# Attention passes of a streaming encoder: where in a pass ScalarE and GpSimd split the next q and a tile of w_out

### Which function is being tuned?

```python
logits = jnp.einsum('bthgd,btkhd->bthgk', qg, kg) * (HEAD_DIM ** -0.5)
logits = jnp.where(valid[:, :, None, None, :], logits, neg)
p = jax.nn.softmax(logits, axis=-1)
o = jnp.einsum('bthgk,btkhd->bthgd', p, vg)
...
yb = rms_norm(ob, g_b) * jax.nn.silu(zb)
y = jnp.concatenate([ya, yb], axis=-1) @ w_out
x_out = x + gate[:, None] * y
```

### What was edited?

Two helper functions say at which head the splits stand, and both ScalarE's and GpSimd's lists use them. For the first pass nothing moves. For every later pass the split of the next q (`q_hi` on ScalarE, `q_lo` on GpSimd) moves from behind the fourth exponential to behind the second, and the split of a `w_out` tile (`woa_hi`, `woa_lo`) from behind the fourth to behind the third. The same instructions run; the loads and SyncE's list are as they were.

```diff
+def next_q_at(n):
+
+    return n % GROUP == (GROUP - 1 if n < GROUP else 1) and n // GROUP + 1 < len(PASSES)
+
+
+def wo_tile_at(n):
+
+    k = n // GROUP - WO_PASS
+    return k if n % GROUP == 2 and 0 <= k < KT else None
...
             for kind, n in attention_order():
                 if kind == "head":
-                    p_ = n // GROUP
-                    if n % GROUP == GROUP - 1 and p_ + 1 < len(PASSES):
-                        split_q(p_ + 1)
-                    k = p_ - WO_PASS
-                    if n % GROUP == GROUP - 1 and 0 <= k < KT:
+                    if next_q_at(n):
+                        split_q(n // GROUP + 1)
+                    k = wo_tile_at(n)
+                    if k is not None:
                         pool.wait_ge(wo_hi_done, k + 1)
...
                 nc.scalar.activation(w, w, ACT.Exp, bias=small[0:rows_, 0, n % 8:n % 8 + 1], scale=-1.0,
                                      accum_out=small[0:rows_, 2, n % 8:n % 8 + 1]).then_inc(exp_done, 1)
-                p_ = n // GROUP
-                if n % GROUP == GROUP - 1 and p_ + 1 < len(PASSES):
-                    split_q(p_ + 1)
-                k = p_ - WO_PASS
-                if n % GROUP == GROUP - 1 and 0 <= k < KT:
+                if next_q_at(n):
+                    split_q(n // GROUP + 1)
+                k = wo_tile_at(n)
+                if k is not None:
                     act.wait_ge(wo_in[k % 2], 16 * (k // 2 + 1))
```

### What does the profiler show before the change?

How to read it: one execution, slowest core, us unless ns; L and a number is a source line. 1 busy time by engine, 2 the same in 40 slices (tenths; PEclk the granted TensorE clock), 3 DMA queues, 4 the chain that set the end, 5 groups by cost and what they waited for, 6 DMA issues and landing times.

```text
span 1100.3 us, 15848 instructions
## 1 busy us (share of the span) xinstructions
PE 1011.0 (92%) x5658; PEld 901.0 (82%) x5658; DVE 764.7 (70%) x1679; ACT 503.7 (46%) x845; POOL 389.7 (35%) x247
## 2 busy tenths in 40 slices
PE   6989898999999999999999984988899699999995
PEld 3679767999989999999999983666777578888873
DVE  1577698999994269999999994656676436543345
ACT  4433366412223677777763224666767424111111
POOL 0122366411212255555556541234332323222120
PEclk9989999999999999999999997999999899999998
DMA  9612001222324122222225222333332327232221
GB/s 295 206 43 68 20 1 41 80 79 79 115 68 120 43 82 83 82 83 83 82 62 175 80 83 95 84 92 96 97 97 74 99 59 239 73 119 87 77 67 57
DMA packets 128284, 100.79 MB, mean 92 GB/s; under 512 B 12177, under 2 KB 119201, under 8 KB 128225
## 3 DMA queue, kind: packets, MB, share of 16 engines
q1 hardware_dynamic: 128224, 100.04, 30.9%
HBM read 74.04 MB, written 25.99 MB: 91 GB/s over the span
## 4 chain that ended last, share of the span: by engine, by line
PE 72%; DVE 12%; issue 6%; ACT 5%; DMA 2%; SPq 1%; POOL 1%; ACTq 0%; DVEq 0%
PE ps L590 21%; PE ps L591 21%; PE ps L592 21%; PE ps L1765 2%; PE ps L1495 2%; DMA q_raw<-q_scratch 1%; PE ps L1480 1%; DVE tie_rank L2117 1%; PE ps L1590 1%; DVE bias L2048 1%; DVE tie_eq L2120 1%; PE ps L1658 1%; PE ps L1591 1%; DVE scores L2112 1%; DVE pt_lo L2257 1%
## 5 line engine op out<-in xcount | busy, mean ns | idle before, releaser
L590 PE MATMUL ps<-h_hi,w_hi 128*128 128x364 f32 (+1 forms) x984 | 325.7, 331 | 4.8 <-DVE h_lo L1951 4.1
L591 PE MATMUL ps<-h_lo,w_hi 128*128 128x364 f32 (+1 forms) x984 | 324.5, 330 | 0.0
L592 PE MATMUL ps<-h_hi,w_lo 128*128 128x364 f32 (+1 forms) x984 | 324.3, 330 | 0.0
L909 POOL TENSOR_TENSOR w_lo<-w_raw,w_hi 128x1024 fp32r<-128x1024 f32 (+1 forms) x41 | 101.2, 2468 | 309.3 <-ACT w_hi L1102 239.4
L2048 DVE TENSOR_SCALAR_CACHE_REDUCE bias<-scores,thr,pick 128x1024 bf16<-128x1024 f32 (+6 forms) x217 | 210.5, 970 | 0.0
L590 PEld LDWEIGHTS ps<-h_hi,w_hi 128*128 128x128 f32 (+1 forms) x984 | 184.7, 188 | 6.5 <-issue 4.2
L591 PEld LDWEIGHTS ps<-h_lo,w_hi 128*128 128x128 f32 (+1 forms) x984 | 184.9, 188 | 1.4
L592 PEld LDWEIGHTS ps<-h_hi,w_lo 128*128 128x128 f32 (+1 forms) x984 | 184.7, 188 | 0.7
L1117 ACT ACTIVATE stage<-ps 128x364 f32<-128x364 f32 (+1 forms) x66 | 29.6, 472 | 142.2 <-PE ps L592 134.3
L1021 POOL TENSOR_TENSOR y_lo<-y_raw,y_hi 128x1024 fp32r<-128x1024 f32 (+1 forms) x18 | 42.7, 2371 | 124.7 <-ACT y_hi L1374 124.7
L1102 ACT ACTIVATE w_hi<-w_raw 128x1024 fp32r<-128x1024 f32 (+1 forms) x41 | 43.2, 1054 | 55.1 <-PE ps L592 52.5
(11 more groups left out here) (261 smaller groups left out, 2096.7 us busy)
## 6 DMA issues: line engine op xcount, KB each, us to landing
w_raw<-in_w_in SPq DMA_DIRECT2D x40, 512.0 KB, 4.6
w_mod_raw<-in_w_mod SPq DMA_DIRECT2D x8, 1024.0 KB, 12.3
y_raw<-y_scratch SPq DMA_DIRECT2D x16, 512.0 KB, 4.4
wo_raw<-in_w_out SPq DMA_DIRECT2D x10, 512.0 KB, 4.9
q_scratch<-stage SPq DMA_DIRECT2D x8, 546.0 KB, 3.6
y_scratch<-y_a SPq DMA_DIRECT2D x8, 546.0 KB, 3.5
zb_scratch<-stage SPq DMA_DIRECT2D x8, 546.0 KB, 3.8
x_in<-in_x_prompt SPq DMA_DIRECT2D x8, 512.0 KB, 8.3
```

The lines of the kernel that those rows point to most:

```text
L590: nc.tensor.matmul(out, w_part_hi, x_hi, start=first, stop=False)
L591: nc.tensor.matmul(out, w_part_hi, x_lo, start=False, stop=False)
L592: return nc.tensor.matmul(out, w_part_lo, x_hi, start=False, stop=last)
L909: pool.tensor_tensor(w_lo[:, slot, :, 0:width], w_raw[:, slot, :, 0:width], f32(w_hi[:, slot, :, 0:width]), ALU.subtract).then_inc(w_lo_do ...
```

### What were the times without the change?

| | |
|---|---|
| median of three runs | 1101.74 us |
| profiled execution, its own time | 1102.07 us |
| its span | 1100.3 us |
| TensorE busy | 1011.0 us (92%) |
| VectorE busy | 764.7 us (70%) |
| ScalarE busy | 503.7 us (46%) |
| GpSimd busy | 389.7 us (35%) |
| TensorE busy from 760 to 850 us of the span | 80.88 of 90 us |
| TensorE busy from 850 to 895 us of the span | 33.99 of 45 us |

### What happened to the run time?

The edit cost 0.97% of the run time.

The kernel after takes 1114.05 us in the median of six runs (1111.39 to 1115.57), the kernel before 1102.64 us (1100.52 to 1107.88). The ratio is 1.0097, with a 95% interval from 1.0071 to 1.0124: the change makes the kernel about 1.0% slower, 11.4 us by the medians. The profiled execution has a span of 1113.6 us.

What follows compares the result with a forecast made beforehand. TensorE is busiest in attention but waits for ScalarE at each change of pass. Losses of 4 and 5.2 us less 3.5 gained give nearly 6 us; some taken off for slack, the forecast is 1106 us, range 1098 to 1110.

Steps and rivals of the forecast that it cites:

- every term of the sum: Passes 1 to 15: losses of 4 and 5.2 us less a gain of 3.5 us, nearly 6 us slower.
- That ScalarE would stand in the short passes and in the last ones, and gain only in the long ones: Behind the second exponential, the load of q will have landed only in long passes; elsewhere ScalarE stands.
- The gain of 3.5 us in passes 6 and 8 to 12: Long passes: splits move into free ScalarE gaps, off the change of pass, gaining 3.5 us in all.
- 0.3 to 1.2 us a change of pass: Pass boundaries: gain from taking q_hi and woa_hi, together 1.56 us, off that spot, only where the gap is free.
- A loss of 4 us in passes 1 to 5 and 7: Short passes: ScalarE stands before the third exponential, waiting for the load of q; 4 us lost.
- A loss of 5.2 us in passes 13 to 15 (2.4, 1.9 and 0.9): Last short passes: TensorE delayed 5.2 us in all, since the load, already late before, is not moved.
- I take off some for slack in the turned tiles made ahead: Whole sum: tiles turned ahead hide some waiting, so nearly 6 us is reduced to forecast 1106 us.
- The way by which the forecast said it could be wrong: Two turns made ahead hide short-pass waits; eight boundaries give back 12.5 us against 5.2 lost: 1094.5 us.

### Why was the prediction right about the side and wrong about the size?

The main cause of the slowdown: with the split of the next q behind the second exponential, ScalarE reaches it before that q has landed and stands there, with the rest of its list behind it. Its waits for the load rose from 10.4 us in 3 places to 24.1 us in 11. With the same order on ScalarE and GpSimd, and only the loads issued earlier, the kernel took 1090.4 us, against 1114.05 for the change as it was and about 1102.5 for the kernel before. The same earlier loads took only 6.3 us off the kernel before. So the work itself, in its new place, costs nothing on the whole that the times show.

The forecast was 1106 us, slower, with a range up to 1110 us; measured were 1114.05. The step that failed is the price of a wait: ScalarE's standing was found and placed rightly, but every term of the sum counted only the wait and put the slower matmuls that came with it at nothing, without a reason.

- **That ScalarE would stand in the short passes and in the last ones, and gain only in the long ones: right.** ScalarE's longest wait was 6.0 us, and the passes in question are longer or shorter accordingly (only passes 3 and 8 stayed as they were). Moving q alone (1115.2 us) or the w_out tiles alone (1101.22 us), against about 1102.5 before, shows that q carries the loss.
- **The gain of 3.5 us in passes 6 and 8 to 12: right in the sum.** By the distances of the pass ends, these passes became 3.5 us shorter in all. Single passes gained from nothing (pass 8) to 1.36 us (pass 10), where 0.3 to 1.2 us a change of pass had been expected.
- **A loss of 4 us in passes 1 to 5 and 7: too small.** It was 7.0 us. TensorE's idle time in these passes grew by 3.5 us, near the forecast; the other 3.5 us are longer busy time of the same matmuls. This is one mis-sized term.
- **A loss of 5.2 us in passes 13 to 15 (2.4, 1.9 and 0.9): too small.** It was 6.6 us (4.39, 1.39 and 0.85): 4.2 us of idle time and 2.4 us of longer busy time. This is the other mis-sized term.
- **"I take off some for slack in the turned tiles made ahead": the wrong way.** This step turned a sum of nearly 6 us into a forecast of 4, where passes 1 to 16 lost 10.26. The tiles that TensorE turns (transposes) ahead of their use hid little in pass 13, where it idled for 5.09 of the 5.75 us that ScalarE stood; what they hid elsewhere is not shown.

The term that was missing is TensorE's clock. Every duration in the sum was taken at the clock of the kernel before, as if a wait cost only its own length. In pass 13 ScalarE stood for 5.75 us, TensorE idled for 5.09 us at one stretch, where its longest wait had been 2.79, and the next 4.40 us ran at a granted clock of 0.50, at which a matmul of 0.40 us took 0.63. The longer idle time accounts for 2.30 us of that pass's loss of 4.39 us, close to the forecast of 2.4; the slower matmuls for the rest. Over passes 1 to 16 the same matmuls were busy 7.5 us longer, beside a loss of 10.26 us. When q alone was moved it was 6.8 beside 10.6 us. Not all of it lengthens a pass: in pass 16 they were busy 1.37 us longer, and the pass took only 0.16 us more. No run varied the clock by itself, and ends of matmuls are modelled, so this share is read from the traces and not isolated.

The Trainium skill, page "TensorE: Matmul & The Clock Gate", section "HAM oscillation — how this bites in real kernels", describes matmul groups that wait for a load between them: the clock gate falls to half in the wait, so that the next group starts slow. The trace agrees: the stretch behind the 5.09 us of idling shows 0.50.

A further 2.54 us of the profiled execution were lost ahead of the end of pass 0, at a clock of 0.70 in place of 0.81. They were in no term. The kernel before with only its loads moved took 30.45 us there in place of 27.76, at 0.69, with its splits unmoved, so most of it is not shown to belong to the change. A smaller part may: the moved split for pass 2 stands in this stretch, and ScalarE waited 0.77 us there for its load.

The way by which the forecast said it could be wrong, the waits of the short passes hidden and 12.5 us gained at eight changes of pass against 5.2 us lost, so that the kernel takes 1094.5 us, did not come about. The kernel with early loads took 1090.4 us by another way: the loads were moved, and the new places were worth 5.8 us of it, against 1096.18 us for the early loads in the kernel before. What kept the change from that gain was SyncE's order, where the load of q waited behind the store of a pass's output. The prediction saw that the load's time was not moved, and that was the right thing to look at.

### What carries over to other kernels?

Before moving an instruction forward in the list of an in-order engine, ask when its operands arrive, not only whether the engine has a gap there; if they come later than the new place, everything behind it waits too, and the load has to move with it. When a split moves earlier, the buffer it reads is free earlier: see whether the queue that refills it can use that. The Trainium skill, page "DMA: Bandwidth & Descriptors", section "Rules for kernel authors", says to issue a load early and to wait for it late. The runs agree: the earlier load alone brought 0.5%, and with the new places 1.0%. And where a change opens waits on TensorE, price the matmuls behind them at the lower clock as well: here a 128x512 matmul took 0.40 us at the one and 0.63 at the other, and which of them a wait would bring was not told by its length alone (below).

### What did the runs show that was not expected?

- An idle time of 2.79 us in pass 13 of the kernel before left the clock at 1.00 (its next 3.95 us); one of 5.09 us, in the same pass of the kernel after, was followed by 4.40 us at 0.50. There the pass lost nearly twice the idle time that was added. But the last wait alone does not tell the clock behind it: in pass 14 TensorE waits 1.92 us at the same matmul in both kernels, and about 1 us later the same 128x512 matmul takes 0.40 us before and 0.63 after. Before:

```profile
863.77 0.39 PE L590 MATMUL ps<-k_hi,q_hi 128*128 128x256 f32 x1 [1.92 <-DVE small L2248]
...
864.82 0.40 PE L591 MATMUL ps<-woa_lo,y_hi 128*128 128x512 f32 x1
```

After:

```profile
874.67 0.38 PE L601 MATMUL ps<-k_hi,q_hi 128*128 128x256 f32 x1 [1.92 <-DVE small L2257]
...
875.86 0.63 PE L602 MATMUL ps<-woa_lo,y_hi 128*128 128x512 f32 x1
```

- With its earlier issue the load of q also became faster: it landed after 2.9 us in the median in place of 4.2, and at most 4.0 in place of 6.4. In the old place it was issued right behind the load of the gate (`silu_zb`), in pass 13 also behind two loads of 512 KB for the projection. That this neighbourhood is the reason is likely but was not tested by itself.
- The six kernels' executions reach attention at different times (665.39 to 668.12 us), although they are alike up to there, and the stretch to the end of pass 0, which holds at most one moved split, varied from 27.76 to 30.45 us with the clock from 0.82 to 0.69. A difference of 2 us in one pair of traces says little if it lies there.
